# Two output halves of each GLA head: in sequence, or interleaved over two sets of buffers

## The edit

Each half becomes a list of seven steps, and the two lists are run alternately, step by step: gate projection of half 0, then of half 1; the four transposes of either half, alternating; the two GpSimd products; the two output projections. Half 1 gets weight slot 1, the bank `PS[0]`, and `BA[0]`, `FA`, `BA[1]` in place of `BA[2]`, `FB`, `BA[3]`. Since `BA[1]` also holds the state `SBg`, the state's first copy now names `BA1` too.

```diff
--- before.py
+++ after.py
@@ -897,7 +897,7 @@
         def g_init(z, hd=hd):
             def g():
                 ld(SFg, d_sg[:, hd, z, :], ['SFg'])
-                copy('pool', SBg, SFg, ['SFg'], ['SBg'])
+                copy('pool', SBg, SFg, ['SFg'], ['SBg', 'BA1'])
             return g
 
         def g_prep(bi, hd=hd):
@@ -1022,17 +1022,33 @@
             if bi + 1 < 8:
                 lists.append(g_prep(bi + 1))
             interleave(lists)
-        for half in range(2):
-            load_w(d_owin, 2048 + hd * 256 + half * 128, 0)
-            proj(0, lambda t4, tsl, ps, pr: act(BA[2][:, tsl], ps, ACT.Silu, [pr], ['BA2']))
+        def half_groups(half, hd=hd):
+            slot, SZ, nSZ, TF, nTF, OBh, nOB, pT, nT = ((0, BA[2], 'BA2', FB, 'FB', BA[3], 'BA3', PS[1], 1) if half == 0 else
+                                                         (1, BA[0], 'BA0', FA, 'FA', BA[1], 'BA1', PS[0], 0))
+            G = []
+
+            def ga():
+                load_w(d_owin, 2048 + hd * 256 + half * 128, slot)
+                proj(slot, lambda t4, tsl, ps, pr: act(SZ[:, tsl], ps, ACT.Silu, [pr], [nSZ]))
+            G.append(ga)
+
+            def gt(t4):
+                def f():
+                    tsl = slice(t4 * 512, (t4 + 1) * 512)
+                    for k in range(4):
+                        mm(pT[:, k * 128:(k + 1) * 128], VTG[:, t4 * 4 + k, half * 128:(half + 1) * 128], IDB[:], True, True,
+                           [('VTG', t4 * 4 + k), 'IDB'], [('ps', nT)])
+                    ts('dve', TF[:, tsl], pT[:], VEC[:, V_GN + half:V_GN + half + 1], None, ALU.mult, None, [('ps', nT), 'VEC'], [nTF])
+                return f
             for t4 in range(4):
-                tsl = slice(t4 * 512, (t4 + 1) * 512)
-                for k in range(4):
-                    mm(PS[1][:, k * 128:(k + 1) * 128], VTG[:, t4 * 4 + k, half * 128:(half + 1) * 128], IDB[:], True, True,
-                       [('VTG', t4 * 4 + k), 'IDB'], [('ps', 1)])
-                ts('dve', FB[:, tsl], PS[1][:], VEC[:, V_GN + half:V_GN + half + 1], None, ALU.mult, None, [('ps', 1), 'VEC'], ['FB'])
-            tt('pool', BA[3][:], FB[:], BA[2][:], ALU.mult, ['FB', 'BA2'], ['BA3'])
-            wout_partial(1, d_owout, hd * 2 + half, BA[3], 'BA3')
+                G.append(gt(t4))
+
+            def gm():
+                tt('pool', OBh[:], TF[:], SZ[:], ALU.mult, [nTF, nSZ], [nOB])
+            G.append(gm)
+            G.append(lambda: wout_partial(1, d_owout, hd * 2 + half, OBh, nOB))
+            return G
+        interleave([half_groups(0), half_groups(1)])
 
     ftsl = [slice(t4 * 512, (t4 + 1) * 512) for t4 in range(4)]
     sumsq_rstd(ftsl[0], 0)
```

## The program it belongs to

```python
def _mixer_gla(h, s0, w_in, w_out, gk1, gk2, gk_b, g_norm):
    ...
    q, k, v, zg = jnp.split(h @ w_in, ODD_SPLITS, axis=-1)
    ...
    o, s_fin = _gla_chunk_scan(_orient(qh, qh), _orient(khh, khh), _orient(vh, vh),
                               _orient(g[0], g[1]), s0.astype(f32))
    o = _unorient(o)
    o = o * lax.rsqrt(jnp.mean(o * o, axis=-1, keepdims=True) + NORM_EPS) * g_norm
    o = o.reshape(b, t, GLA_DV_TOTAL) * jax.nn.silu(zg.astype(f32))
    return o.astype(h.dtype) @ w_out, s_fin
...
        x = (x.astype(f32) + gate * y.astype(f32)).astype(x.dtype)
```

## Where the time went without the edit

| what | value |
|---|---|
| time, median of 2 runs | 6140.51 us (6130.46 to 6150.55) |
| time of the profiled execution | 6170.89 us |
| its span, slowest of 8 cores | 6169.4 us (others from 6130.8 us) |
| busy, TensorE / VectorE / ScalarE / GpSimd | 53% / 54% / 37% / 29% |
| chain that ended last | PE 28%, DVE 26%, issue 16%, POOL 12%, ACT 10%, DMA 7% |
| granted TensorE clock of the slowest core | 0.615 of full speed |

### One profiled run, no edit

The page is one execution under the profiler, slowest core; times in us unless marked ns, Lnnn a source line. Parts: engine busy times, 40 slices in busy tenths (PEclk is TensorE's granted clock), DMA queues, the critical chain, the costliest instruction groups (busy, mean ns, idle before and its releaser), DMA issues.

```text
span 6169.4 us, 73331 instructions; the slowest of 8 cores (6130.8 to 6169.4 us)
## 1 busy us (share of the span) xinstructions
PE 3252.6 (53%) x16943; PEld 1690.2 (27%) x17088; DVE 3331.2 (54%) x6807; ACT 2281.9 (37%) x5099; POOL 1813.7 (29%) x1892
## 2 busy tenths in 40 slices
PE   1455555655655655555565565555565444544444
PEld 1121122432432332333243243233233211211111
DVE  4323323774774675576477477477467524343344
ACT  0212223433442443443343344344244334334243
POOL 0212222333332333332333333333233323232322
PEclk9766666656655566565665655665655555655555
DMA  7011000000000000000000000000000000000101
GB/s 224 21 31 34 28 24 23 4 4 21 4 4 18 6 5 19 5 5 19 4 5 4 20 4 4 21 4 4 18 6 5 6 18 27 23 24 22 33 15 68
DMA packets 146238, 128.62 MB, mean 21 GB/s; under 512 B 6912, under 2 KB 131328, under 8 KB 144800
## 3 DMA queue, kind: packets, MB, share of 16 engines
q1 hardware_dynamic: 145824, 123.92, 6.7%
HBM read 98.73 MB, written 25.17 MB: 20 GB/s over the span
## 4 chain that ended last, share of the span: by engine, by line
PE 28%; DVE 26%; issue 16%; POOL 12%; ACT 10%; DMA 7%; DVEq 1%; ACTq 0%; POOLq 0%; SPq 0%; another core or an unknown queue 0%
PE ps L273 28%; DVE UNI L282 7%; POOL X L282 3%; DVE UNI L279 3%; DMA WRAW<-ewin 3%; DVE GS L291 2%; POOL T L282 2%; DVE X L291 2%; DVE UNI L291 2%; ACT UNI L277 2%; ACT T L299 2%; ACT UNI L299 1%; DVE FB L291 1%; DVE UNI L502 1%; DMA WRAW<-ada 1%
## 5 line engine op out<-in xcount | busy, mean ns | idle before, releaser
L273 PE MATMUL ps<-UNI 128*128 128x128 bf16 (+2 forms) x9056 | 1490.0, 310 | 1131.3 <-DVE UNI L282 630.3
L273 PEld LDWEIGHTS ps<-UNI 128*128 128x128 bf16 x9056 | 895.8, 125 | 1644.0 <-issue 1521.0
L277 ACT ACTIVATE UNI<-ps 128x256 bf16<-128x256 f32 (+2 forms) x2196 | 782.0, 372 | 1170.2 <-PE ps L273 1163.2
L273 PE MATMUL ps<-HT,WRAW 128*128 128x512 bf16 x2822 | 780.2, 443 | 268.0 <-ACT FA L277 120.0
L282 DVE TENSOR_TENSOR UNI<-ps,UNI 128x256 bf16<-128x256 f32 x1536 | 651.4, 424 | 311.2 <-PE ps L273 187.8
L279 DVE CAST UNI<-ps 128x256 bf16<-128x256 f32 x1280 | 536.1, 419 | 230.5 <-PE ps L273 218.6
L273 PE MATMUL ps<-BA,WRAW 128*128 128x512 bf16 x739 | 360.0, 580 | 476.2 <-DVE X L291 192.7
L291 DVE SCALAR_TENSOR_TENSOR X<-ps,MOD,X 128x512 f32<-128x512 f32 x480 | 346.1, 746 | 458.1 <-PE ps L273 221.1
L273 PEld LDWEIGHTS ps<-HT,WRAW 128*128 128x128 bf16 x2880 | 315.6, 111 | 737.7 <-issue 576.4
L282 POOL TENSOR_TENSOR X<-X,T 128x512 f32<-128x512 f32 x288 | 361.7, 1265 | 389.0 <-ACT T L299 269.5
L299 ACT ACTIVATE T<-ps,MOD 128x512 f32<-128x512 f32 x288 | 190.8, 686 | 701.1 <-PE ps L273 460.3
(11 more groups left out here) (151 smaller groups left out, 4869.1 us busy)
## 6 DMA issues: line engine op xcount, KB each, us to landing
WRAW<-ewin SPq DMA_DIRECT2D x64, 512.0 KB, 4.0
WRAW<-ada SPq DMA_DIRECT2D x36, 512.0 KB, 6.6
WRAW<-owin SPq DMA_DIRECT2D x24, 512.0 KB, 4.1
X<-xT SPq DMA_DIRECT2D x8, 1024.0 KB, 17.5
WRAW<-ewout SPq DMA_DIRECT2D x16, 512.0 KB, 3.5
o_wkv<-GS SPq DMA_DIRECT2D x128, 64.0 KB, 1.5
o_gla<-GS SPq DMA_DIRECT2D x64, 128.0 KB, 1.7
yT<-FA SPq DMA_DIRECT2D x32, 256.0 KB, 2.1
```

The lines of the kernel that those rows point to most:

```text
L273: P.op('pe', lambda e: e.matmul(out, lhsT, rhs, start=start, stop=stop), reads=r, writes=w)
L277: P.op('act', lambda e: e.activation(out=out, in_=in_, func=ACT.Copy), reads=r, writes=w)
```

## A guess before measuring

The prediction took the output halves as bound by successive steps, no engine full; 5 (transposes) + 2 (clock) - 2 (casts) = 5 us a head, 20 us for four heads, gave 6120 us, range 6095 to 6145 us.

## Measured

Change in run time: -0.37%.

The changed kernel takes 6115.38 us (median of 27 runs, 6107.39 to 6150.66) beside 6137.85 us for the kernel before (26 runs): a ratio of 0.9963 with a 95% interval of 0.9954 to 0.9972, or some 22.5 us less. The forecast was 6120 us with a range of 6095 to 6145 us.

The account below looks back on a forecast made before the run.

Parts of the forecast that it names:

- The output halves are bound by steps that follow one another: In the output halves of the four GLA heads no engine is full; the steps follow one another.
- With one bank TensorE and VectorE take turns of 1.46 us: Transposes of a head: eight turns cost 11.7 us; two banks leave 6.0 us and a 0.7 us start, about 5 us less.
- the 10 us in which TensorE was busy for 1.16 us: Stretch of a half where transposes and evacuations were said to take turns through one bank.
- The second projection, now behind the first, gains about 2 us from the clock: Second gate projection of a head: its 9.92 us would be 7.3 us at full clock; 2 us counted.
- The slower way that the prediction named: Low clock in both projections, casts and GpSimd's order outweigh the turns by some 6 us a head: 6165 us.
- some 2 us for both: Charge a head for the second gate's cast behind Silu and the second output weights' cast behind the first output projection.
- None of the 8 us of the two GpSimd products is hidden: Both products, 4.06 us each, stay in GpSimd's order ahead of the output weights' cast, so nothing is hidden.
- 5 + 2 - 2: Saving a head in us: transposes 5, second projection's clock 2, less 2 for the two casts; 20 us for four heads.

## Looking back

### Why the prediction was right

The measured cause is the second PSUM bank for the transposes. With it undone and the new order kept, the kernel took 6123.98 us, ratio to before 0.9987 (0.9970 to 1.0005); with the bank alone and the old order it took 6115.93 us, ratio 0.9954 (0.9937 to 0.9971), against 0.9963 (0.9954 to 0.9972) and 6115.38 us for the whole change, where 6120 us were forecast. In the traces a head became 6.03 us shorter, and 4.66 us of that are lost again when the bank alone is undone.

- *The output halves are bound by steps that follow one another, not by a full engine.* Right. The busy shares of all engines stayed within a point while a head's halves went from 97.79 to 91.76 us.
- *With one bank TensorE and VectorE take turns of 1.46 us; with two, VectorE alone bounds them, about 5 us less a head.* Right, and slightly too small: transposes to first product fell from 11.68 to 5.80 us, 5.9 us. The estimate counted all eight turns (6.7 us); the first product needs only half 0's evacuations and starts beside the last of half 1. That overlap is due to the order: with one bank alone put back the stretch was still 1.0 us shorter than before. The second set of buffers has a part too, which the estimate did not see: with two banks but one buffer `FB` the evacuations stood 0.88 us apart, since each waits for VectorE's own write to `FB` before it, and with `FB` and `FA` in turn 0.73 us. The Trainium skill, "PSUM — Partial Sum Buffer", in its summary of rules for kernel authors, tells one to aim at a different bank when PSUM is read while matmuls run. The traces agree and give the price here: TensorE waited some 1.01 us a turn in one bank, and mostly 0.28 to 0.42 us in the changed kernel. One reading behind the estimate was loose: the 10 us in which TensorE was busy for 1.16 us also hold most of the GpSimd product (4.62 us); the transposes themselves take 5.8 us a half.
- *The second projection, now behind the first, gains about 2 us from the clock.* Right, but the change hardly collected it. In one head on core 7, the second projection followed an output projection granted 0.50 before, its own stretch was granted 0.74, and it took 9.2 us; now it follows the first, is granted 1.00 throughout and takes 6.9 us. In the mean of all heads and cores it went from 9.09 us at 0.77 to 7.22 us at 0.98, a gain of 1.9 us. With the wait between the two removed by a cast on VectorE, a head's projections took 16.13 us, against 18.32 us before. The slower way that the prediction named, both projections at the low clock, did not come: the first was granted 0.77 in the mean and the second 0.98. The Trainium skill, "TensorE: Matmul & The Clock Gate", in "Part 1: The HAM clock gate", names half and full rate (1.2 and 2.4 GHz) as the states of this gate. The traces agree where it matters: 32 matmuls took 6.87 us at a granted 1.00, and a stretch at 0.82, part at either level, took 8.55 us for as many.
- *The second gate's cast may stand behind the Silus, and the second output weights' cast waits for the first output projection; some 2 us for both.* Right in sum: the first cost a wait of 2.1 us in that head and 1.9 us in the mean of all, which ate the clock's gain (projections 18.32 to 17.97 us). The second cast was moved rather than added: one cast fewer ahead of the output projections (10.54 to 9.26 us), one between them (57.26 to 58.72 us), 0.2 us in all.
- *None of the 8 us of the two GpSimd products is hidden.* Right but for 0.6 us beside the last evacuation: they run back to back at 4.05 us each while TensorE does nothing.

So 5 + 2 - 2 came out as 5.9 + 1.9 - 2.1 (1.9 us of wait at the seam, 0.2 us for the moved cast), which is 5.7 us a head. The rest of the 6.0 us in the traces is mainly the first projection, which was granted a higher clock in the execution of the changed kernel than in that of before, and is not owed to the change. Four times 5.7 us is 23 us, and the timed medians differ by 22.5 us. What remains unsettled is small: whether the interleaving adds anything to the two banks. The traces say about 4 us of 6115, no more than stages that no edit touched differ between two executions; the timed intervals of the two kernels overlap and cannot tell.

### What to carry to other kernels

When two engines take turns over one buffer, look at the idle time in front of both: here 1.01 us and 0.71 us around 0.38 and 0.75 us of work, which a second bank brought down to the longer of the two, and changing one index did nearly all that the larger rearrangement did. When work is put back to back, follow each engine's own order to the seam: a 1.05 us cast recorded behind four activations made TensorE wait 2.1 us, about as much as the closer packing had won. And read a small gain in the stage it belongs to: here two profiled executions differed by 46.0 us in the mean of their cores, of which 24.8 us lay between the first gate projection and the last output projection.

### What was not expected of the hardware

In the second head on core 7, TensorE's granted clock was still 1.00 in the 2.0 us in which it waited for the cast, and the projection behind it ran at 1.00 throughout. In the 9.2 us of the two products, with no matmul, the mean was 0.52, and it was 0.56 in the output projection that followed, where TensorE was busy for 16.07 of 27.3 us. So the gap itself cost its own length and no clock.

The length of the transposes also decided at which clock they ended. First the changed kernel behind its transposes, then the transposes of the run with one bank and the new order, cut in two; the columns are stretch, length, busy time and (count) of PE, PEld, DVE, ACT and POOL, granted clock, DMA share and GB/s:

```profile
5449.70:5458.60 8.90, 0.00 (x0) 0.00 (x1) 0.32 (x1) 0.00 (x0) 8.78 (x3) 0.50 0.00 0
```

```profile
5428.00:5433.80 5.80, 1.77 (x21) 1.15 (x19) 3.00 (x4) 0.60 (x1) 0.00 (x0) 1.00 0.00 0
5433.80:5438.40 4.60, 1.44 (x13) 0.75 (x11) 2.25 (x3) 0.00 (x0) 0.00 (x0) 0.50 0.00 0
```

With two banks the transposes were over before the clock fell to its lower level, 1.2 GHz. With one bank and eight turns they were not: TensorE was busy for 1.77 of the first 5.8 us, then the granted clock stood at 0.50, the four matmuls of a turn took 0.58 us instead of 0.38 us, and VectorE waited 0.91 us for them instead of 0.64 us. So the slow turn-taking was itself slowed.
